# Stick-breaking attention: transposing the weights by piece, and giving a long chunk's value product in two parts

## The diff under test

With `TRANSPOSES = "piece"` each piece is transposed by a DMA of its own after its product, with a semaphore count for each piece. The product with the values of a prompt chunk whose tiles have two pieces (queries from 1,024 on) is given in two parts: "upper", key blocks 8 and up, 9 units of the planner's clock after the product of the last tile's upper piece, and "lower", key blocks 0 to 7, the same time after the product of its lower piece. Both parts accumulate in `psO`. The diff also has a number of staging slots (`VSLOTS`) and a distance for the logits (`AHEAD`); with the values given, 2 and 1, the number of buffers and the order of the work are those of before, but `mst` lies ahead of `qTs` in memory.

```diff
+VSLOTS = 2
+AHEAD = 1
+TRANSPOSES = "piece"
...
+    mst = [ra.alloc("mst%d" % i, [128, 512], F32) for i in range(2)]
+    vst = (vst + mst)[:VSLOTS]
...
-        def plan_av(t):
+        def plan_av(t, part):
             ch = t.chunk
-            final = t is ch.tiles[-1]
+            final = t is ch.tiles[-1] and part != "upper"
...
                 plan_mult(m)
+                if TRANSPOSES == "piece":
+                    add("T", t=m.t, ps=[m])
+                    if not m.final and m.t.sample is None and m.t is m.t.chunk.tiles[-1]:
+                        due.append((clock + LAG, lambda t=m.t: plan_av(t, "upper")))
                 if m.final:
-                    if TRANSPOSE == "dma":
+                    if TRANSPOSES == "piece":
+                        pass
+                    elif TRANSPOSE == "dma":
                         tile_out(m.t)
...
                     if m.t is m.t.chunk.tiles[-1] or m.t.chunk.sample:
-                        due.append((clock + LAG, lambda t=m.t: plan_av(t)))
+                        part = "lower" if TRANSPOSES == "piece" and m.t.sample is None and not m.first else "all"
+                        due.append((clock + LAG, lambda t=m.t, part=part: plan_av(t, part)))
...
+        def transposed(e, t, part):
+
+            if TRANSPOSES == "tile":
+                e.wait_ge(s_tr[t.t % 8], 16 * (t.t // 8 + 1))
+            else:
+                for p in t.ps:
+                    if part == "all" or (p.c0 > 0) == (part == "upper"):
+                        e.wait_ge(s_tr[p.p % 8], 16 * (p.p // 8 + 1))
...
                     for q in ([t] if ch.sample else ch.tiles):
-                        if TRANSPOSE == "dma":
-                            e.wait_ge(s_tr[q.t % 8], 16 * (q.t // 8 + 1))
-                        else:
-                            e.wait_ge(s_ea, q.tp)
-                    if ch.cg and (not ch.sample or t.sample == 0):
+                        transposed(e, q, st.part)
+                    if ch.cg and st.part != "lower" and (not ch.sample or t.sample == 0):
                         e.wait_ge(s_gate, ch.cg)
                     if not ch.sample:
                         e.wait_ge(s_vl[ch.h % 2], 64 * v_loads[(ch.s, ch.h)].no)
-                        for kb in range(4 * ch.c + 4):
+                        k0, k1 = 8 if st.part == "upper" else 0, 8 if st.part == "lower" else 4 * ch.c + 4
+                        for kb in range(k0, k1):
                             q0 = max(kb - 4 * ch.c, 0) * 128
-                            ins = e.matmul(psO[:, q0:512], lhsT=vtok[ch.h % 2][:, kb, :], rhs=at[:, kb, q0:512], start=kb == 0, stop=True,
-                                           skip_group_check=kb > 0)
+                            first = kb == k0 and st.part != "lower"
+                            ins = e.matmul(psO[:, q0:512], lhsT=vtok[ch.h % 2][:, kb, :], rhs=at[:, kb, q0:512], start=first, stop=True,
+                                           skip_group_check=not first)
...
                 elif st.kind == "T":
                     t = st.t
-                    e.wait_ge(s_mu, t.md)
-                    at_least(e, s_mup, t.mp)
-                    if t.t > 7:
-                        e.wait_ge(s_tr[t.t % 8], 16 * (t.t // 8))
+                    n = t.t if TRANSPOSES == "tile" else st.ps[0].p
+                    c0, c1 = st.ps[-1].c0, st.ps[0].c1
+                    e.wait_ge(s_mu, st.ps[-1].mu)
+                    if n > 7:
+                        e.wait_ge(s_tr[n % 8], 16 * (n // 8))
                     if t.chunk.prior is not None:
                         e.wait_ge(s_av, t.chunk.prior.av)
-                    e.dma_start_transpose(at_place(t), AS[:, t.off:t.off + t.n]).then_inc(s_tr[t.t % 8], 16)
+                    e.dma_start_transpose(at_place(t, c0, c1), AS[:, t.off + c0:t.off + c1]).then_inc(s_tr[n % 8], 16)
```

More of the change, by code:

```diff
@@ L109, in build_nc @@
     vtokc = [ra.alloc("vtokc%d" % i, [128, 2, 1024], BF16) for i in range(3)]
-    mst = [ra.alloc("mst%d" % i, [128, 512], F32) for i in range(2)]
-    om = [ra.alloc("om%d" % i, [128, 1024], F32) for i in range(2)]
-    ASR = 8192
+    om = [ra.alloc("om%d" % i, [128, 1024], F32) for i in range(AHEAD + 1)]
+    ASR = 8192 if AHEAD == 1 else 7168
     AS = ra.alloc("AS", [128, ASR], BF16)
@@ L162, in halves, with staged @@
         return [(now(name) + 1 - i) // 2 for i in range(2)]
+    def staged():
+        return [(now("v") + VSLOTS - 1 - i) // VSLOTS for i in range(VSLOTS)]
     def thirds(name):
@@ L342, in m_item @@
         st = add("m", g=group("act"), u=unit("m", s, j // 2), s=s, j=j, side=side, t0=t0, n=n,
-                 need=hT_at[(SAM_NORM, TT) if n == DS else (s, t0 // 128 + 3)], m=m)
+                 need=hT_at[(SAM_NORM, TT) if n == DS else (s, t0 // 128 + 3)], m=m, vs=staged(),
+                 opens=j == 0 and side == 0 and t0 < 1024)
         evict_later(st, lambda: add("mstore", st=st))
@@ L349, in v_load @@
         v_loads[(s, h)] = Rec("values", s=s, h=h, no=tick("vl%d" % (h % 2)), left=0)
-        push(v_loads[(s, h)], "vload", 4, need=need, vs=halves("v"))
+        push(v_loads[(s, h)], "vload", 4, need=need, vs=staged())
     head_ready = {}
@@ L495, in tile_out @@
             if TRANSPOSE == "dma":
-                add("T", t=t)
+                add("T", t=t, ps=t.ps)
             else:
@@ L512, in plan_av @@
                 ensure(v_loads[(s, ch.h)])
-            add("AV", ch=ch, t=t, final=final)
+            add("AV", ch=ch, t=t, final=final, part=part)
             if ch.sample and not final:
@@ L537, in plan_attention @@
         pump(4)
-        add("Z", p=flat[0], zfree=[tenant[b] for b in (3, 4) if b in tenant])
-        add("S", p=flat[0])
+        for nx in flat[:AHEAD]:
+            add("Z", p=nx, zfree=[tenant[b] for b in (3, 4) if b in tenant and nx is flat[0]])
+            add("S", p=nx)
         for j, p in enumerate(flat):
@@ L566, in plan_attention @@
             pump(1 + len(loader) // 12)
-            if j + 1 < len(flat):
-                nx = flat[j + 1]
+            if j + AHEAD < len(flat):
+                nx = flat[j + AHEAD]
                 if nx.cache is not None:
@@ L604, in plan_attention @@
             plan_mult(m)
-            due.append((clock, lambda: tile_out(m.t)))
-            due.append((clock + LAG, lambda: plan_av(m.t)))
+            if TRANSPOSES == "piece":
+                add("T", t=m.t, ps=[m])
+            else:
+                due.append((clock, lambda: tile_out(m.t)))
+            due.append((clock + LAG, lambda: plan_av(m.t, "lower" if TRANSPOSES == "piece" else "all")))
         while due or fill["items"]:
@@ L691, in plan_seq @@
             tenant[b] = Rec("logits", ev=now("piece"))
-        add("bstart", ms=halves("ms"), ksc=now("ksc"), kss=halves("ksc"), ks=halves("kc"), kc=now("kc"), vs=halves("v"), av=now("av"))
+        add("bstart", ms=halves("ms"), ksc=now("ksc"), kss=halves("ksc"), ks=halves("kc"), kc=now("kc"), vs=staged(), av=now("av"))
         pend = None
@@ L803, in build_nc @@
         issue_unit(i, 0)
-        pump(KC)
+        if i == 0 or VSLOTS == 2:
+            pump(KC)
     for s in range(NSEQ):
@@ L826, in build_nc @@
         s_ed = sem("s_ed")
-        s_vs = [sem("s_vs%d" % i) for i in range(2)]
+        s_vs = [sem("s_vs%d" % i) for i in range(VSLOTS)]
         s_vl = [sem("s_vl%d" % i) for i in range(2)]
@@ L971, in tensor @@
                     ins.then_inc(s_z, 1)
[L972 to L979, removed]
                 elif st.kind == "AV":
@@ L1079, in scalar @@
                     e.wait_ge(s_pg, st.g.f + 1)
-                    if st.v > 1:
-                        e.wait_ge(s_vs[st.v % 2], 16 * (st.v // 2))
-                    e.activation(out=vst[st.v % 2][0:st.ntok, :], in_=st.g.bank[0:st.ntok, :], func=AF.Identity).then_inc(s_ea, 1)
+                    if st.v >= VSLOTS:
+                        e.wait_ge(s_vs[st.v % VSLOTS], 16 * (st.v // VSLOTS))
+                    e.activation(out=vst[st.v % VSLOTS][0:st.ntok, :], in_=st.g.bank[0:st.ntok, :], func=AF.Identity).then_inc(s_ea, 1)
                 elif kind == "evict q":
@@ L1102, in scalar @@
                         e.wait_ge(s_ms[st.m % 2], 16 * (st.m // 2))
+                    if VSLOTS == 4 and st.opens:
+                        e.wait_ge(s_vs[2 + st.m % 2], 16 * st.vs[2 + st.m % 2])
                     e.activation(out=mst[st.m % 2][:, 0:st.n], in_=st.g.bank[:, 0:st.n], func=AF.Sigmoid).then_inc(s_ea, 1)
@@ L1123, in scalar @@
                     e.wait_ge(s_z, p.p + 1)
-                    if p.p > 1:
-                        e.wait_ge(s_sc, p.p - 1)
-                    e.activation(out=om[p.p % 2][:, 0:L], in_=zb[p.p % 2][:, 0:L], func=AF.Sigmoid, scale=-SCALE).then_inc(s_om, 1)
+                    if p.p > AHEAD:
+                        e.wait_ge(s_sc, p.p - AHEAD)
+                    e.activation(out=om[p.p % (AHEAD + 1)][:, 0:L], in_=zb[p.p % 2][:, 0:L], func=AF.Sigmoid, scale=-SCALE).then_inc(s_om, 1)
```

(18 more changed lines are left out.)

## The program it belongs to

```python
def stick_breaking(q, k, v, q_start):
    z = jnp.einsum('bqhd,bkhd->bhqk', q, k,
                   preferred_element_type=jnp.float32) * (SB_HEAD_DIM ** -0.5)
    mask = kpos[None, :] < qpos[:, None]
    log_beta = jax.nn.log_sigmoid(z)
    log_1m = jnp.where(mask, log_beta - z, 0.0)
    after = lax.cumsum(log_1m, axis=3, reverse=True) - log_1m
    a = jnp.where(mask, jnp.exp(log_beta + after), 0.0)
    out = jnp.einsum('bhqk,bkhd->bqhd', a, v.astype(jnp.float32))
...
h = rmsnorm(x, norm_g)
q, k, v, ga, u, gb, mg = split_proj(h, w_in)
x = merge_out(x, stick_breaking(q, k, v), ga, multi_scale_pool(u), gb, mg, w_br_a, w_br_b, w_out)
```

## The kernel as it stood

| | |
|---|---|
| time, median of 3 runs | 2076.93 us (2074.56 to 2088.7) |
| the profiled execution | 2089.6 us, span 2088.1 us on its slowest core (cores 2061.3 to 2088.1) |
| busy: TensorE | 1680.1 us (80%) |
| busy: VectorE | 1394.5 us (67%) |
| busy: ScalarE | 940.1 us (45%) |
| busy: GpSimd | 657.3 us (31%) |
| chain that ended last, largest shares | TensorE 42%, DMA 20%, issue 11%, VectorE 11%, ScalarE 7% |
| DMA in that chain | transposition AT<-AS 10%, v_p<-vst 3%, gates<-mst 2% |
| VectorE busy, 400 to 600 us | 167.18 of 200 us |
| TensorE busy, 400 to 600 us | 167.87 of 200 us |
| DMA share, 400 to 600 us | 0.86 |

### Its profile

One profiled execution on the slowest core, in us unless ns is written; L12 is line 12 of the kernel. 1 busy time (PEld: TensorE's weight loads), 2 busy tenths in 40 slices (PEclk: granted clock), 3 DMA queues, 4 the chain that ended last, 5 costly groups with the idle time before them and its releaser, 6 DMA issues.

```text
span 2088.1 us, 33792 instructions; the slowest of 8 cores (2061.3 to 2088.1 us)
## 1 busy us (share of the span) xinstructions
PE 1680.1 (80%) x8524; PEld 764.8 (37%) x8524; DVE 1394.5 (67%) x1591; ACT 940.1 (45%) x1613; POOL 657.3 (31%) x993
## 2 busy tenths in 40 slices
PE   5877677778888899687978888887777667999796
PEld 3433333333333344343433333343333233444342
DVE  4477776878888686465424897887867766673434
ACT  4466564666666222232135676665656551220202
POOL 3533241311220563312524322123313106635040
PEclk9988898989998999899999999999989889999998
DMA  8799797998887722775847878889979785227564
GB/s 227 144 165 167 124 144 156 143 155 147 157 139 168 174 38 32 188 243 180 183 155 127 151 133 157 156 152 174 158 132 162 144 153 111 31 32 184 181 172 151
DMA packets 461925, 307.51 MB, mean 147 GB/s; under 512 B 329776, under 2 KB 401456, under 8 KB 461744
## 3 DMA queue, kind: packets, MB, share of 16 engines
q1 hardware_dynamic: 373632, 214.35, 44.5%
q0 software_dynamic: 88112, 91.00, 29.7%
HBM read 218.17 MB, written 85.38 MB: 145 GB/s over the span
## 4 chain that ended last, share of the span: by engine, by line
PE 42%; DMA 20%; issue 11%; DVE 11%; ACT 7%; POOL 4%; SPq 3%; DVEq 0%; ACTq 0%; POOLq 0%
DMA AT<-AS 10%; PE psG L929 8%; PE psO L994 6%; PE psG L1048 5%; PE psG L1020 4%; DVE PS L1219 4%; PE psG L937 4%; PE z L1048 3%; PE z L1020 3%; PE psG L920 3%; PE z L953 3%; DMA v_p<-vst 3%; ACT AS L1133 2%; DMA gates<-mst 2%; SPq L1490 2%
## 5 line engine op out<-in xcount | busy, mean ns | idle before, releaser
L1126 ACT ACTIVATE om<-z 128x1024 f32<-128x1024 f32 (+7 forms) x404 | 319.3, 790 | 345.6 <-PE z L953 145.1
L1219 DVE TENSOR_TENSOR_SCAN PS<-om 128x128 bf16<-128x128 f32 (+7 forms) x260 | 350.9, 1350 | 136.3 <-ACT om L1126 123.2
L929 PE MATMUL psG<-hT,W 128*128 128x512 bf16 (+1 forms) x1728 | 383.0, 369 | 41.4 <-DMA W<-w_h 13.0
L1219 DVE TENSOR_TENSOR_SCAN PS<-om,PS 128x1024 bf16<-128x1024 f32 x136 | 319.1, 2346 | 31.5 <-ACT om L1126 31.0
L1133 ACT ACTIVATE AS<-z 128x1024 bf16<-128x1024 f32 (+7 forms) x404 | 320.2, 793 | 4.8 <-DMA AT<-AS 4.8
L937 PE MATMUL psG<-hT,W 128*128 128x512 bf16 (+1 forms) x1152 | 264.8, 376 | 13.8 <-ACT mst L1103 9.9
L953 PE MATMUL z<-kT,qT 128*128 128x512 bf16 (+3 forms) x640 | 184.9, 362 | 96.7 <-ACT AS L1133 90.3
L929 PEld LDWEIGHTS psG<-hT,W 128*128 128x128 bf16 x1728 | 155.7, 100 | 221.5 <-issue 71.6
L1232 DVE TENSOR_TENSOR AS<-AS,PS 128x1024 bf16<-128x1024 bf16 (+7 forms) x404 | 222.4, 551 | 0.4
L1370 POOL CAST kT<-kst 128x512 bf16<-128x512 f32 x64 | 72.0, 1126 | 423.4 <-ACT kst L1095 423.4
L994 PE MATMUL psO<-AT,vtok 128*128 128x512 bf16 (+3 forms) x640 | 143.2, 375 | 65.8 <-DMA AT<-AS 64.3
(11 more groups left out here) (122 smaller groups left out, 2209.7 us busy)
## 6 DMA issues: line engine op xcount, KB each, us to landing
gates<-mst SPq DMA_DIRECT2D x128, 256.0 KB, 2.9
gt<-gates SPq DMA_DIRECT2D x64, 512.0 KB, 5.3
v_p<-vst POOLq DMA_DIRECT2D x64, 256.0 KB, 3.8
k_p<-kst SPq DMA_DIRECT2D x64, 256.0 KB, 4.5
o<-xp SPq DMA_DIRECT2D x32, 512.0 KB, 4.2
y_p<-o SPq DMA_DIRECT2D x32, 512.0 KB, 2.9
xt<-xp SPq DMA_DIRECT2D x28, 512.0 KB, 6.9
W<-w_h POOLq DMA_DIRECT2D x128, 96.0 KB, 5.1
```

Of the source, the lines that this page charges most:

```text
L929: ins = e.matmul(st.g.bank[:, 0:st.n], lhsT=Wh[st.u.slot][:, kc, j, :], rhs=hT[:, kc, st.t0:st.t0 + st.n], start=kc == 0, stop=kc == KC - 1)
L1126: e.activation(out=om[p.p % 2][:, 0:L], in_=zb[p.p % 2][:, 0:L], func=AF.Sigmoid, scale=-SCALE).then_inc(s_om, 1)
L1219: e.tensor_tensor_scan(out=P_[:, p.c1:p.c0:-1], data0=src_, data1=src_, initial=init, op0=ALU.mult, op1=ALU.bypass).then_inc(s_sc, 1)
```

## A guess before measuring

The prediction took VectorE's chain of scans and products to bound the attention stretches, with TensorE almost as busy. From 2077 us it took 35 us of shorter waits and added 15 us for issues: 2057 us, range 2022 to 2098 us.

## Timing with the edit

New time over old: 0.9944, so faster.

With the change the kernel takes 2069.2 us in the median of 19 runs (2061.08 to 2178.8), beside 2086.22 us for the kernel before in 19 runs of its own. The ratio is 0.9944, 95% interval 0.9925 to 0.9963: 11.7 us faster (7.7 to 15.6), about half a per cent. The ratio leaves out disturbed executions, which is why it isn't that of the two medians. The profiled execution of after has a span of 2067.5 us on its slowest core, core 6.

The account below looks back on a forecast made before the run.

Parts of the forecast that it names:

- That the kernel gets faster by less stopping of TensorE ahead of the product: Attention stretches: TensorE does upper key blocks before the last piece lands, which is 1,024 columns, not up to 2,048.
- The gain's size: TensorE's waits for transposed weights, prompt chunks and samples: about a third off 104.3 us, some 35 us.
- the forecast gain of 20 us: Whole kernel: 35 us of shorter waits less 15 us for added issues, net 20 us.
- The price of the issues, 15 us: SyncE's queue: 136 added issues, 150 to 198 us there, about 15 us reaching the path through later gate stores.
- The way to the other side: SyncE's queue: half of 150 us shows, ScalarE then TensorE wait for staging buffers, 2117 us; slower by over 1%: 0.19.

## Looking back

### Why the prediction was right in direction and too large

**The main cause.** The change takes two kinds of stops of TensorE down, each by a different part of it, and a microsecond of such a stop is worth about half a microsecond of time on average. The wait for the transposed weights (`AT`) fell from 84.9 to 69.7 us (mean of the cores), and the wait of the logits for ScalarE from 99.2 to 88.9 us. Together that is 25.5 us less waiting; the kernel became 11.7 us faster. Which part of the change takes which wait down is shown by runs; how the time splits between the two is not.

- The first needs the product in two parts. Where it was kept whole, with every transposition by piece, the prompt chunks waited 46.9 us, as before (45.5). With two parts it was 34.1 us (36.9 in a second execution), and 37.9 us where only the last tile of each chunk and the sample tiles were cut. The samples, whose product was never cut, gained 2 to 6 us in the kernels that cut their tiles.
- The second needs the other long tiles cut as well: 88.7 us with all by piece and the product whole, 86.8 us with all but the last, 97.9 us with the last and the samples alone. It fell to 90.7 us too with both transpositions of a long tile issued late, so it doesn't need them early.
- How much time each half gives is open, for two measures disagree. Read on the cores with a granted clock of 0.930 or more, all by piece with the product whole took 5.8 us less than before on the same chip, the last tiles by piece with the product in two parts 6.3 us less, the change 10.7 us less (standard errors 1.3, 1.9 and 1.2 us): about half each. By the slowest core the first was 0.9943 of before (0.9909 to 0.9976), which is the whole gain, and the second 1.0008 (0.9968 to 1.0048), which is none.
- Half a microsecond for each: moving the product 3 units of the planner's clock later in the kernel before took 50.5 us off the two waits and 26 us off the time (ratio 0.9875). Through all eight kernels that were run (their waits against 186.5 us, the mean of the kernel before and of before with `mst` moved) a line through zero has a slope of 0.54. It gives 14.2 us for the change (10.7 measured), 35.3 for the change with the later product (39.0), 3.0 for all but the last tiles by piece (1.5), 9.5 for only the last tiles and the samples by piece (6.3) and 8.7 for two transpositions on each long tile that are both issued after its last product (11.2). The measured numbers are again those of the cores at 0.930 or more. It is an average and no constant: between the two kernels with the later product the change gained 12.9 us for 12.5 us less waiting.

**That the kernel gets faster by less stopping of TensorE ahead of the product** was right. TensorE's wait for AT did fall, and the upper key blocks were done while the last piece was on its way. The prediction called the attention stretches bound by VectorE with TensorE almost as busy; from 400 to 600 us the two are even (TensorE 167.87 us busy, VectorE 167.18).

**The gain's size was the step that failed.** It was put at a third of TensorE's waits for the transposed weights, a third of 104.3 us, 35 us. The 104.3 us were those of the slowest core of one execution; the other seven waited 73.9 to 85.2 us. A third was too much as well: 18% of the mean went. And the 35 us were taken as time, one for one, where the later product shows about one for two. The term worked out from the waits for AT is 15.2 us x 0.54, an estimate of 8 us, not 35. Beside it stands what the prediction didn't have at all: the wait of the logits, 10.3 us x 0.54, near 6 us. That the forecast gain of 20 us came as near to the measured 11.7 us as it did is luck: a gain put 27 us too high, a price of 15 us that isn't there and a missing 6 us partly cancel. The forecast time of 2057 us moreover started from 2077 us, the median of three runs, where that of nineteen is 2086.22 us.

**Why a shorter last transfer takes so little off** can be followed in one of these stops, of 6.62 us (the longest on this core was 15.7). Before, on core 7, with the samples' loads under way (start us, us, then the instruction, and in brackets the idle time ahead of it):

```profile
1674.14 1.01 PE L953 MATMUL z<-kT,qT 128*128 128x512 bf16 x2 [1.62 <-ACT AS L1133]
1681.77 4.64 PE L994 MATMUL psO<-AT,vtok 128*128 128x512 bf16 x12 [6.62 <-DMA AT<-AS]
1686.20 0.79 PE L953 MATMUL z<-kT,qT 128*128 128x512 bf16 x2
```

And the same place after, on core 6:

```profile
1651.85 1.01 PE L983 MATMUL z<-kT,qT 128*128 128x512 bf16 x2 [1.56 <-ACT AS L1153]
1656.34 1.23 PE L1015 MATMUL psO<-AT,vtok 128*128 128x512 bf16 x4 [3.48 <-DMA AT<-AS]
1660.40 3.57 PE L1015 MATMUL psO<-AT,vtok 128*128 128x512 bf16 x8 [2.83 <-DMA AT<-AS]
1663.76 0.85 PE L983 MATMUL z<-kT,qT 128*128 128x512 bf16 x2
```

One stop of 6.62 us has become two, 3.48 and 2.83 us, with four matmuls between them. From the start of the logits ahead to the start of those behind it is 12.06 us before and 11.91 us after; it is one place on two cores, so it shows the pattern and not the mean. The stretches of both bear on why (stretch, its us, then busy us of TensorE, its weight loads, VectorE, ScalarE, GpSimd, and at the end granted clock, DMA share, GB/s). Before:

```profile
1675.00:1681.00 6.00, 0.15 (x1) 0.00 (x0) 5.74 (x6) 2.54 (x4) 0.00 (x0) 0.50 1.29 174
1681.00:1687.00 6.00, 5.23 (x15) 2.01 (x15) 1.40 (x3) 0.22 (x1) 0.00 (x0) 0.52 0.07 25
```

After:

```profile
1653.00:1660.00 7.00, 1.23 (x4) 0.43 (x4) 6.46 (x7) 2.28 (x3) 0.00 (x0) 0.50 1.36 149
1660.00:1665.00 5.00, 4.32 (x11) 1.49 (x11) 0.69 (x1) 0.35 (x2) 0.00 (x0) 0.50 0.01 5
```

While TensorE stands, the DMA share is 1.29 and 1.36, and it is 0.07 and 0.01 when the product runs. This fits a landing that other traffic delays, and not only the size of the transposition. Over all cores of before a transposition of 2,048 columns landed 4.3 us after the start of its issue at the least and 6.6 us on average, one of 1,024 columns 3.0 and 5.7 us: half the size took 1.3 us off the least and 0.9 us off the mean. VectorE is busy for 5.74 of 6 us and 6.46 of 7 us of the stop: it works on while TensorE stands. That is the likely reason why a microsecond of such a stop isn't a microsecond of time; it is argued from these rows and from no run. The Trainium skill, "Perfetto Trace Analysis", section DMA Optimizations, says that splitting DMAs may let the whole finish sooner if the DMA engines are generally idle. Here they were not (1.29 and 1.36), and between these two places the difference is 0.15 us; a test of that condition it isn't.

**The price of the issues, 15 us, was the second step that failed.** It isn't there. It was an allowance for the SyncE queue's added issues, which the prediction priced at 150 to 198 us on the queue by the least and the median length of an issue. With all 136 added issues and none of them early, the kernel took 0.9951 of the time of before (0.9895 to 1.0007); with 96 of them, 0.9984 (0.9955 to 1.0013). The issues of all transpositions grew by 94 us, from 520 to 615 us, since a transposition of 2,048 columns took 3.56 us to issue on average and one of 1,024 columns 1.67 us before. SyncE's queue had waited 364.0 us for VectorE's products and with the change waits 267.9: the issues went into idle time, as the prediction had it of nearly all of them, and the 15 us that it left for the path don't show in any run. The Trainium skill, "DMA: Bandwidth & Descriptors", section Rules for kernel authors, advises coalescing many small transfers; a piece of 128 to 1,024 columns is 32 to 256 KB here (columns x 128 rows x 2 bytes), so only the shortest is under the 64 KB that it names, and this case gained by cutting.

**The way to the other side**, a time of 2117 us because added issues hold up the stores behind them, didn't come. Stores are held up by long issues, and these were there before. On core 7 of before (the timeline, as above):

```profile
1622.89 6.88 SPq L1490 DMA_TRANSPOSE AT<-AS  x1
...
1629.86 1.01 SPq L1478 DMA_DIRECT2D gates<-mst  x2
...
1637.47 0.22 ACT L1103 ACTIVATE mst<-psG 128x64 f32<-128x64 f32 x1 [11.74 <-DMA gates<-mst]
...
1638.20 0.96 DVE L1219 TENSOR_TENSOR_SCAN PS<-om 128x384 bf16<-128x384 f32 x1 [10.75 <-ACT om L1126]
...
1638.84 0.69 PE L953 MATMUL z<-kT,qT 128*128 128x512 bf16 x2 [12.32 <-ACT AS L1133]
```

One issue of 6.88 us stands ahead of two gate stores, and the store itself then takes 7.53 us to land, at a DMA share of 1.21 (1630 to 1638 us); so the long issue is about half of this stop, and the store's slow landing the rest. ScalarE waits 11.74 us for a staging buffer, VectorE 10.75 us for ScalarE, TensorE 12.32 us for both. It is a wait of the logits for ScalarE. From 1630 to 1638 us TensorE and VectorE are both busy for 0.00 us: here, unlike in the stop above, a microsecond of stop is a microsecond of time. As means, ScalarE's wait for the gate stores was 95.5 us in 28 stops before and 99.9 us in 40 stops after: about the same time in shorter stops. The longest on any core went from 15.1 to 11.8 us, and that of the logits from 15.7 to 11.4.

The whole fall in the logits' wait lies in its long stops. Those of over 5 us summed to 31.6 us a core before and 17.1 us after, a fall of 14.5 us, while the shorter ones grew by 4.2. They go with the long issues in nearly all of the kernels (transpositions whose issue took over 5 us, and the logits' stops of over 5 us in sum, both as means of the cores):

| kernel | issues over 5 us | logits' stops over 5 us, us |
|---|---|---|
| before | 16.8 | 31.6 |
| before, `mst` moved | 17.3 | 30.7 |
| before, product at 12 | 17.3 | 33.3 |
| only last tiles and samples by piece | 10.0 | 28.1 |
| all but those by piece | 7.4 | 12.6 |
| two issues, both late | 4.1 | 18.4 |
| all by piece, product whole | 4.4 | 17.8 |
| the change | 3.1 | 17.1 |
| the change again | 4.6 | 16.0 |
| the change, product at 12 | 4.6 | 14.7 |

That fewer long issues are why the logits wait 10 us less is argued from this; no run changed the length of an issue alone, and it isn't shown.

**What stays open:** whether cutting each long transfer in two without sending anything early is as good as the change (0.9951, and the intervals overlap), how the time splits between the two halves, since each is worth little more than the measurement's interval, and what sets the worth of a microsecond of stop from place to place.

### What to carry to other kernels

Read a wait that a change is to shorten on all cores and not on the slowest one, and find out what a microsecond of it is worth before it is put in a sum: here one number, the distance of the product, showed 26 us for 50. Look also at whether the other full engine works through the stop. Where a consumer stops for the last of several transfers, ask first whether it can come later or have other work in between: the later product alone gave about twice what the change did, and both together 2.2%. Added issues on a queue that waits for its producers cost nothing measurable here, where they fitted into its idle time; what goes with the long stops is one long issue ahead of a store that somebody needs.

### What the runs showed of the hardware

- The least length of a transposition's issue depends little on its size, the usual length does. Over the eight cores of before the least was 1.10 us for 128 columns, 1.22 for 1,024 and 1.33 for 2,048; the mean was 1.19, 1.67 and 3.56 us (sizes by the order of the plan). Two issues of 1,024 columns thus take about as long as one of 2,048. The long ones come under dense traffic: the one of 6.88 us lies in a stretch with a DMA share of 1.23 (1622 to 1630 us). The longest on any core was 11.8 us before and 7.7 us after.
- The product behind such a stop can run at the lower of the clock's two levels. On core 7 of before the granted clock was 1.00 from 1672 to 1673 us, 0.58 in the microsecond after, in which TensorE did nothing, and 0.50 from 1674 on; from 1670 to 1672 TensorE had been busy for 0.59 of 2 us. So it had fallen ahead of the long stop. It stood at 0.50 in the stop and 0.52 in the 6 us after it, and the 12 matmuls of the product took 4.64 us, where 16 took 3.13 us at 504.68 us with a granted clock of 1.00 (504 to 508 us). From 1686 to 1688, behind the product, it was 0.80. After the change, on core 6, cutting the stop in two with 1.23 us of matmuls between didn't bring the clock back (0.50 in both stretches), and 8 matmuls took 3.57 us.
